# Retention samples' output as one fp32r product over 96 stacked rows, with the last gates and the last bank emptying placed earlier

**Trace summary.** One profiled execution on the slowest core, in us unless ns is written; L12 is line 12 of the kernel. 1 busy time (PEld: TensorE's weight loads), 2 busy tenths in 40 slices (PEclk: granted clock), 3 DMA queues, 4 the chain that ended last, 5 costly groups with the idle time before them and its releaser, 6 DMA issues.

```text
span 1010.5 us, 19184 instructions
## 1 busy us (share of the span) xinstructions
PE 979.3 (97%) x7240; PEld 931.1 (92%) x7240; DVE 752.2 (74%) x1338; ACT 568.3 (56%) x960; POOL 380.8 (38%) x597
## 2 busy tenths in 40 slices
PE   8999999989999999999999999999999999999996
PEld 7998887766799999999999989998989999999995
DVE  6886898986767999984458757777665799998543
ACT  6637676854456666664443465666545666555531
POOL 3112241441115777760016512222311477777101
PEclk9999999999899999999999999999999999999998
DMA  8563554526464554445547637666644454444541
GB/s 306 190 235 125 177 174 158 201 105 196 148 215 167 168 167 167 164 147 195 167 138 232 227 132 219 209 199 206 209 143 168 159 169 167 163 162 164 193 136 47
DMA packets 65260, 177.22 MB, mean 175 GB/s; under 512 B 6080, under 2 KB 24512, under 8 KB 65168
## 3 DMA queue, kind: packets, MB, share of 16 engines
q1 hardware_dynamic: 64880, 174.86, 52.1%
q0 software_dynamic: 288, 1.12, 0.3%
HBM read 154.92 MB, written 21.05 MB: 174 GB/s over the span
## 4 chain that ended last, share of the span: by engine, by line
PE 85%; DVE 8%; ACT 3%; issue 2%; DMA 2%; SPq 1%; DVEq 0%; ACTq 0%
PE bank L823 25%; PE bank L825 24%; PE bank L824 24%; DVE wl L1660 2%; DMA raw<-wts 2%; PE bank L879 1%; ACT wh L1254 1%; PE bank L1192 1%; PE bank L1160 1%; DVE E L2063 1%; PE bank L1122 1%; DVE cy L1787 1%; DVE st L1950 1%; PE bank L891 1%; PE bank L1166 0%
## 5 line engine op out<-in xcount | busy, mean ns | idle before, releaser
L1254 ACT ACTIVATE wh<-raw 128x1024 fp32r<-128x1024 f32 x257 | 270.7, 1057 | 297.0 <-PE bank L825 286.0
L1660 DVE TENSOR_TENSOR wl<-raw,wh 128x1024 fp32r<-128x1024 f32 x257 | 316.0, 1233 | 158.7 <-ACT wh L1254 156.8
L823 PE MATMUL bank<-hH,wh 128*128 128x288 f32 x1160 | 350.4, 302 | 3.9 <-DVE wl L1660 2.1
L824 PE MATMUL bank<-hL,wh 128*128 128x288 f32 x1160 | 342.4, 295 | 0.0
L825 PE MATMUL bank<-hH,wl 128*128 128x288 f32 x1160 | 341.5, 294 | 0.0
L823 PEld LDWEIGHTS bank<-hH,wh 128*128 128x128 f32 x1160 | 218.1, 188 | 7.2 <-DVE wl L1660 2.5
L824 PEld LDWEIGHTS bank<-hL,wh 128*128 128x128 f32 x1160 | 218.3, 188 | 0.8
L825 PEld LDWEIGHTS bank<-hH,wl 128*128 128x128 f32 x1160 | 218.5, 188 | 0.0
L1787 DVE SCALAR_TENSOR_TENSOR cy<-pad,vec,cy 128x304 f32<-128x304 f32 (+1 forms) x212 | 144.4, 682 | 4.5 <-ACT cy L1302 0.6
L2254 POOL COPY pad<-fst 128x16 f32<-128x16 f32 x88 | 94.4, 1077 | 67.4 <-DVE cy L1787 67.4
L823 PE MATMUL bank<-upH,wh 128*128 128x288 f32 x352 | 104.4, 297 | 0.0
(11 more groups left out here) (341 smaller groups left out, 1612.8 us busy)
## 6 DMA issues: line engine op xcount, KB each, us to landing
raw<-wts SPq DMA_DIRECT2D x257, 512.0 KB, 3.3
st<-r_in SPq DMA_DIRECT2D x9, 512.0 KB, 7.3
r_out<-st SPq DMA_DIRECT2D x9, 512.0 KB, 4.5
st<-c_in SPq DMA_DIRECT2D x8, 514.0 KB, 6.6
c_out<-st SPq DMA_DIRECT2D x8, 514.0 KB, 5.1
sts<-h_in SPq DMA_DIRECT2D x12, 256.0 KB, 5.4
h_out<-sts SPq DMA_DIRECT2D x12, 256.0 KB, 2.3
st3r<-r_in SPq DMA_DIRECT2D x4, 512.0 KB, 6.3
```

Source lines behind the costliest of these rows:

```text
L823: mm(out, h, xh, start=(k == 0), stop=False)
L824: mm(out, h, xl, start=False, stop=False)
L1254: s.do(act(wh[:, c % RING, :], raw[:, c % RING, :], ACT.Copy), hi_ready)
L1660: do(tt(wl[:, c % RING, :], raw[:, c % RING, :], wh[:, c % RING, :].bitcast(F32), ALU.subtract), lo_ready)
```

**Timings so far.**

- median of 3 runs: 1013.66 us (1012.42 to 1014.55)
- the profiled execution: 1012.27 us, span 1010.5 us
- TensorE products busy: 979.3 us, 97% of the span
- TensorE weight loads busy: 931.1 us, 92%
- VectorE busy: 752.2 us, 74%
- ScalarE busy: 568.3 us, 56%
- GpSimd busy: 380.8 us, 38%
- chain that ended last: TensorE 85%, VectorE 8%, ScalarE 3%
- samples' output product (L1182): 64 records, starting from 598.6 to 741.8 us

**Computes.**

```python
def step(S, inp):
    qc, kc, vc = inp
    s = jnp.einsum('blhd,bshd->bhls', qc, kc) * intra
    o = jnp.einsum('bhls,bshv->blhv', s, vc) + jnp.einsum('blhd,bhdv->blhv', qc, S) * cross
    S_new = S * chunk_decay[:, None, None] + jnp.einsum('bshd,bshv->bhdv', kc * into, vc)
    return S_new, o
...
y = head_norm(o, norm_g) * jax.nn.silu(g.astype(f32))
return y.astype(h.dtype) @ w_out, S
```

**Change tried.** The scores of the 32 samples get a stack of their own, `sps`: rows 0 to 31 and 64 to 95 hold them rounded to fp32r (ScalarE), rows 32 to 63 the remainder (GpSimd), each four times side by side. One fp32r product of 96 rows by 128 columns with `vst` then gives all four quarters of the output. In the last head, the gates 13, 14 and 15 are taken together between steps 1 and 2, `inverse` and `normalise` of the head before come ahead of step 3, and VectorE's `back` of that head comes ahead of its next weight split.

```diff
+        sps = nc.alloc_sbuf_tensor_at("sps", [P, 4, NS], F32R, offset=at_sst)
 ...
+        sps_hi, sps_ready = sem("sps_hi"), sem("sps_ready")
 ...
             def sample_out(h):
                 hg, w = AH + h, CV
                 out = free_bank(f"ros{h}")
-                for quad in QUAD:
-                    last = mm(out[quad, 0:w], Sp[0:NS, hg % 2, TP + P:BLK], rvA[0:NS, h, 2, :], start=True, stop=True)
+                pe.wait_ge(vst_ready, hg + 1)
+                pe.wait_ge(sps_ready, h + 1)
+                last = mm(out[:, 0:w], sps[STACK].rearrange("p a t -> p (a t)"), vst[STACK, 0:CV], start=True, stop=True)
                 last.then_inc(mix_done, 1)
 ...
+            def samples_high(h, hg):
+
+                wait_empty(eng, f"rsc{h}")
+                for row in (ROW[0], ROW[2]):
+                    s.do(act(sps[row], bc(Sp[0:NS, hg % 2, TP + P:BLK], 1, 4), ACT.Copy), sps_hi)
 ...
                 step(h, 0)
-                for i in ((2 * h - 1, 2 * h) if h else (0,)):
-                    gate(i)
-                log_and_exp()
+                if h + 1 < CH:
+                    for i in ((2 * h - 1, 2 * h) if h else (0,)):
+                        gate(i)
+                    log_and_exp()
 ...
                 if h > 1:
                     back("r", h - 2, y_odd)
+                if h + 1 == CH:
+                    for i in range(2 * h - 1, 2 * h + 2):
+                        gate(i)
+                    log_and_exp()
                 step(h, 2)
 ...
                     s.do(act(vst[row, 0:CV], rvA[0:NS, h, 2, :], ACT.Copy), vst_hi)
+                samples_high(h, hg)
+                if h + 1 == CH:
+                    inverse(hg - 1)
                 step(h, 3)
-                if h:
+                if h and h + 1 < CH:
                     inverse(hg - 1)
                 if h + 1 < CH:
                     keys("r", h + 1, hg + 1)
-            gate(15)
-            log_and_exp()
             split(R_OUT + 3 + 3)
 ...
                     statistics("r", h - 1, hg - 1)
+                if h + 1 == CH:
+                    normalise("r", h - 1, hg - 1)
                 step(h, 3)
                 if h + 1 < CH:
                     value(2 * h + 3)
                     front("r", h + 1, hg + 1)
-                if h:
-                    normalise("r", h - 1, hg - 1)
+                    if h:
+                        normalise("r", h - 1, hg - 1)
+            back("r", CH - 2)
             split(R_OUT + 3 + 3)
-            back("r", CH - 2)
             sample_out(CH - 1)
 ...
+            def samples_low(h, hg):
+
+                eng.wait_ge(sps_hi, 2 * h + 2)
+                do(tt(sps[ROW[1]], bc(Sp[0:NS, hg % 2, TP + P:BLK], 1, 4), sps[ROW[0]].bitcast(F32), ALU.subtract), sps_ready)
 ...
                     do(tt(vst[ROW[2], 0:w], values(h), vst[ROW[0], 0:w].bitcast(F32), ALU.subtract), vst_ready)
+                    settle()
+                    samples_low(h, hg)
                     settle()
```

**Effect.** Change in run time: -0.65%.

The changed kernel takes 1007.27 us, the median of four runs (1004.77 to 1007.52), against 1013.73 us before (1012.42 to 1014.55, four runs). The ratio is 0.9935, 95% interval 0.9921 to 0.9948: 6.5 us faster, between 5.3 and 8.0.

What follows compares the result with a forecast made beforehand. The prediction took TensorE, 97% busy, to bound the kernel where the change acts. It summed 3.5 us for the product in seven heads and 1.3 us for the last head's end: 4.8 off 1013.66, giving 1008.9 us, range 1006.0 to 1011.8.

Steps and rivals of the forecast that it cites:

- both sources: The sample product in the first seven heads, 3.5 us saved, and the end of the last head, 1.3 us net.
- The size of that saving: Sample product of each head: one fp32r product replacing eight fp32 records saves 0.43 us, with the issue gap say 0.5.
- the added copies stay hidden: Two ScalarE copies and one GpSimd subtraction per head: an added microsecond or so hides, low value rows being 5.9 us early.
- The end of the last head: TensorE's 1.83 us bank wait goes; last transposes reached about 5 us sooner, their chain only 2.5 to 3; net 1.3 us.
- the slow pace behind that wait: After TensorE's new wait at the last transposes, it again runs slowly for about 1.6 us.
- What was said to carry the end: Last head: VectorE emptying the bank ahead of the weight split should remove TensorE's 1.83 us wait.
- The way to slower: Score stack late in each head: TensorE waits some 0.5 us eight times, slow pace each time; near 1026 us; slower 0.04.

**Why the prediction was right, and where its sum was off.**

The forecast was 1008.9 us, 4.8 us faster, in a range of 1006.0 to 1011.8; measured were 1007.27 us, 6.5 us faster. The direction and both sources were right, and both were taken too small.

**The main cause is the product.** With the product over 96 stacked rows alone, and the last head's order as before, the kernel took 1009.18 us against 1013.63, ratio 0.9952; with the order alone it took 1010.98. In the traces the stretch of seven heads, from the first head's sample product to the last product for the prompt's state in the last head, shrank from 134.7 to 130.3 us in every kernel that had the new product and in none that had not: 4.4 us, 0.62 us for each product. TensorE bounds this stretch without a wait, so what it saves comes off the end.

**The size of that saving was put at 0.5 us a head; it was 0.62.** The sum counted 0.43 us for the product itself and 0.07 for the gap ahead of it; the seventh head's rows have 0.44 and 0.09. What it missed is that the state updates behind the product got faster too, from 0.57 to 0.47 us for four records. Over seven heads the difference is 0.9 us.

**Why the product got cheaper: the fp32 passes and the gaps, not the count.** A kernel that computed the same output with one fp32 product of 32 rows over all 128 columns, in place of four of 32 columns, gave the product's gain back: 1011.10 us, and a stretch of seven heads of 135.1 us. The four small products overlapped and took 0.56 us together; the one wide fp32 product took 0.63. Ahead of and behind both, TensorE's weight load stood idle, 0.17 us ahead and 0.33 to 0.41 behind; with 96 rows neither gap is there. How the saving divides between passes and gaps was not measured. The Trainium skill, TensorEngine Tiling (Array Packing), Key Properties, says that a change of tiling mode, not merely of tile, drains TensorE. The trace agrees: it has these gaps where products of 32 rows or of 32 columns meet 128-row ones of 128 columns, and none (0.13 us from start to start) where an fp32 product of 128 rows and 128 columns follows an fp32r one.

**That the added copies stay hidden was right.** The stack was complete 3.8 us before its product in the last head, and TensorE waited for it in no head.

**The end of the last head was forecast right as to where the wait goes.** The wait for the bank, 1.83 us, went, and a wait of 1.78 us ahead of the last transposes came in its place, because VectorE's chain of the last head (weight split, sample sum, statistics, normalisation) now ends last. TensorE was ready for those transposes 4.7 us sooner, counted from the last product for the prompt's state; the forecast had about 5. From that same product, the chain ended 2.2 us sooner, where 2.5 to 3 were estimated. The transposes still moved up by 2.9 us, from 16.73 to 13.83, because before TensorE had come to them 0.8 us after the chain's end. The forecast did not count that; so the 2.9 us that its sum holds (1.3 net, and 1.6 given back) came out partly by luck.

**The step that failed is the slow pace behind that wait.** The forecast gave back 1.6 us for it, and so kept only 1.3 us net for the whole end. In the changed kernel's trace the granted clock was 1.00 over the 3.4 us behind the 1.78 us wait, and from the last transposes to the end it took 260.6 us, as before. Where the slow pace did come, in the kernel with the last head's gates left late (a wait of 2.69 us, then a clock of 0.56), that rest took 262.1 us, 1.5 more. So the term was of the right size for a slow pace that the trace does not have. The trace is that of one execution, the fastest of four (1004.77 us; the others 1007.17 to 1007.52), and whether the pace stayed full in the others is not shown: by the traces the gain is 4.4 + 2.9 = 7.3 us, by the medians 6.5, with an interval of 5.3 to 8.0 that leaves room for both.

**What was said to carry the end does not carry it alone.** The forecast named the emptying of the bank ahead of the weight split. With that one line put back the kernel took 1007.14 us, the same as changed within the noise; the wait for the bank came back (1.71 us), but the end of the last head was only 0.8 us longer. ScalarE's gates and `inverse` forward, without VectorE's moves, brought that end to 14.62 us; `inverse` and VectorE's moves without the gates brought it to 14.73. On ScalarE the gate and two table loads of 1.28 us each had stood in front of the last weight split. Counted from the last product for the prompt's state, VectorE's last weight split started at 9.50 us before, at 8.12 with the gates and `inverse` forward, and at 9.09 with `inverse` and VectorE's moves. By these traces the chain's 2.2 us are some 0.9 for the gates, 0.8 for the emptying, and a remainder of 0.5 that fits `inverse`, which was not moved alone. The times do not confirm this division, since the medians of these kernels lie within 0.6 us of each other.

**The way to slower did not occur.** It needed the stack to come late in each head.

**What to carry to other kernels.**

On an engine that is busy without a wait, a small product is priced from the start of the work in front of it to the start of the work behind it, and the work behind it is looked at too: here 0.1 us of 0.63 lay in the four updates that follow. Where operands exist already as a high and low stack, one product over the stack can be cheaper than fp32 products of few rows, even when those overlap. When a wait at the end of a stage goes, the next chain in line ends it: count from there. A slow clock seen behind one wait need not follow another of nearly the same length, so it belongs in the range of a forecast rather than in its sum.

**What the hardware showed.**

- The granted clock behind a wait of TensorE: behind 1.83 us of waiting (the kernel before), 2.39 us (the new product with the old order) and 2.69 us (the gates left late) the products ran for some 3.3 us at the lower level, 0.24 us apart in place of 0.13, beginning 0.3 to 1.3 us after the wait. Behind 1.78 us (the changed kernel), 1.71 us (the emptying put back late), 1.27 us (the new order with the old product) and 1.21 us (one fp32 product over all columns) they ran at full clock from the start. These are one execution each, and none varies the wait alone: 1.83 and 1.78 us lie too close to say that the length decides.
- Four fp32 products into four different quarters of 32 columns took 0.56 us, less than one over all 128 columns with 0.63.
- The same TensorE work ahead of the first retention head's sample product ended between 597.9 and 600.9 us in eight executions. In the windows view of 50 us from 100 to 300 us the granted clock fell in different windows from one execution to the next; a difference of 1 us between two single runs says nothing about a change here.
